# Another order of the stages in a prompt section of a two-branch decoder layer

**Trace summary.** The page is one execution under the profiler, slowest core; times in us unless marked ns, Lnnn a source line. Parts: engine busy times, 40 slices in busy tenths (PEclk is TensorE's granted clock), DMA queues, the critical chain, the costliest instruction groups (busy, mean ns, idle before and its releaser), DMA issues.

```text
span 1440.5 us, 44976 instructions; the slowest of 8 cores (1414.0 to 1440.5 us)
## 1 busy us (share of the span) xinstructions
PE 1138.3 (79%) x16184; PEld 930.5 (65%) x16232; DVE 940.1 (65%) x1904; ACT 774.2 (54%) x1583; POOL 195.6 (14%) x323
## 2 busy tenths in 40 slices
PE   7993366655543568899999989999989998989976
PEld 7992245444421456677777767777777777877865
DVE  0011145456633378879879878887988987888764
ACT  1000011321231686878777677678778777866552
POOL 0010014224400001020020002002101002002000
PEclk9995685656667889899999999999999999998979
DMA  8999826564414735256556475575565653764555
GB/s 216 216 219 136 167 66 101 101 109 89 118 37 153 251 104 161 69 178 206 179 198 199 144 240 164 161 216 172 181 198 191 199 191 137 206 198 129 177 158 188
DMA packets 134832, 234.89 MB, mean 163 GB/s; under 512 B 43002, under 2 KB 44347, under 8 KB 134060
## 3 DMA queue, kind: packets, MB, share of 16 engines
q1 hardware_dynamic: 130720, 210.68, 47.7%
q0 software_dynamic: 1152, 18.12, 9.4%
q10 hardware_dynamic: 2748, 3.21, 0.8%
HBM read 236.37 MB, written 31.85 MB: 186 GB/s over the span
## 4 chain that ended last, share of the span: by engine, by line
PE 52%; DVE 19%; issue 10%; DMA 8%; ACT 8%; SPq 2%; DVEq 1%; POOL 0%; ACTq 0%; another core or an unknown queue 0%; POOLq 0%
PE pv L184 34%; PE pa L184 17%; DMA sb_stg<-wblk 3%; DMA sb_wr<-wblk 2%; DVE sb_acc L176 2%; DVE sb_nd L166 2%; SPq L1598 2%; ACT L193 1%; DMA sb_wf<-w_ada 1%; DVE sb_gt L176 1%; ACT sb_junk L193 1%; ACT sb_thz L193 1%; DVE pv L166 1%; DVE sb_oB L166 1%; DMA sb_XY<-n 1%
## 5 line engine op out<-in xcount | busy, mean ns | idle before, releaser
L184 PE MATMUL pv<-sb_hTp,sb_wr 128*128 128x256 bf16 x1760 | 224.0, 284 | 9.1 <-DVE sb_Cm L166 2.0
L184 PEld LDWEIGHTS pv<-sb_hTp,sb_wr 128*128 128x128 bf16 x1760 | 173.1, 102 | 39.6 <-issue 10.9
L184 PE MATMUL pa<-sb_hTp,sb_wr 128*128 128x256 bf16 x1376 | 170.5, 280 | 5.0 <-DMA sb_wr<-wblk 4.3
L184 PEld LDWEIGHTS pa<-sb_hTp,sb_wr 128*128 128x128 bf16 x1376 | 133.3, 100 | 25.8 <-issue 5.4
L193 ACT ACT_TABLE_LOAD x78 | 100.1, 1283 | 34.7 <-PE pa L184 17.9
L176 DVE SCALAR_TENSOR_TENSOR sb_acc<-sb_QKr,sb_pconv,sb_acc 128x256 f32<-128x256 f32 x192 | 84.5, 481 | 11.3 <-DVE sb_bv L166 1.2
L184 PE MATMUL pv<-sb_sT,sb_wf 128*128 128x17 f32 x384 | 82.4, 375 | 2.8 <-DMA sb_wf<-w_ada 2.0
L184 PEld LDWEIGHTS pv<-sb_sT,sb_wf 128*128 128x128 f32 x384 | 82.3, 333 | 3.0 <-issue 3.0
L166 DVE TENSOR_TENSOR sb_TT<-sb_TT,pv 128x256 bf16<-128x256 bf16 x128 | 53.9, 421 | 30.3 <-PE pv L184 12.3
L193 ACT ACTIVATE sb_NN<-pa 128x512 bf16<-128x512 f32 (+1 forms) x119 | 66.2, 563 | 2.5 <-PE pa L184 2.4
L184 PE MATMUL pv<-sb_wr,sb_mg 128*128 128x256 bf16 x512 | 61.3, 281 | 2.9 <-DVE sb_mg L166 2.3
(11 more groups left out here) (565 smaller groups left out, 2814.9 us busy)
## 6 DMA issues: line engine op xcount, KB each, us to landing
sb_wr<-wblk SPq DMA_DIRECT2D x272, 512.0 KB, 4.5
wblk<-wblk_in POOLq DMA_DIRECT2D x34, 512.0 KB, 12.7
sb_stg<-wblk SPq DMA_DIRECT2D x34, 512.0 KB, 7.8
sb_wf<-w_ada SPq DMA_DIRECT2D x24, 512.0 KB, 9.1
sb_xh<-xall SPq DMA_DIRECT2D x16, 512.0 KB, 7.0
sb_xp<-xall SPq DMA_DIRECT2D x16, 512.0 KB, 4.7
y<-sb_xp SPq DMA_DIRECT2D x16, 512.0 KB, 2.9
sb_HsR<-S SPq DMA_DIRECT2D x8, 256.0 KB, 11.6
```

The source lines that it names most:

```text
L184: return pe.matmul(out, lhsT=lhsT, rhs=rhs, start=start, stop=stop, skip_group_check=True)
```

**Timings so far.**

| | before |
|---|---|
| time, median of 3 runs | 1441.63 us (1441.16 to 1455.43) |
| span of the profiled execution | 1440.5 us (slowest core; cores 1414.0 to 1440.5) |
| TensorE matmul busy | 1138.3 us (79%), 16184 instructions |
| VectorE busy | 940.1 us (65%), 1904 |
| ScalarE busy | 774.2 us (54%), 1583, of it 78 table loads 100.1 us |
| GpSimd busy | 195.6 us (14%), 323 |
| chain that ended last | TensorE 52%, VectorE 19%, issue 10%, DMA 8%, ScalarE 8% |

**Computes.**

```python
h = rmsnorm(x, g_norm) * (1.0 + ada_scale[:, None]) + ada_shift[:, None]
p = h @ w_in
p_shift, z_a, qk_pre, v_b, o_b, i_b, f_b, z_b, gl_a, gl_b = split_cols(p, IN_SIZES)
...
def step(S, inp):                      # RWKV-7, a scan over the tokens, 8 heads of 64
    rt, dt, kt, vt, kkt, at = inp
    sk = jnp.einsum('bhij,bhj->bhi', S, kkt)
    S = (S * dt[:, :, None, :] - sk[..., :, None] * (kkt * at)[..., None, :]
         + vt[..., :, None] * kt[..., None, :])
    return S, jnp.einsum('bhij,bhj->bhi', S, rt)
...
y_a, S_T = rwkv7_mix(r, k, v, wl, al, S0, ...)
out_a = (y_a * jax.nn.silu(z_a.astype(f32))).astype(x.dtype)
...
hb, C_T, n_T, m_T = mlstm_chunkwise(hds(q_b), hds(k_b), hds(v_b), i_pre, logf, C0, n0, m0)
out_b = (jax.nn.sigmoid(o_b.astype(f32)) * hb * jax.nn.silu(z_b.astype(f32))).astype(x.dtype)
merged = jax.nn.sigmoid(gl_a) * (out_a @ w_up_a) + jax.nn.sigmoid(gl_b) * (out_b @ w_up_b)
x = x + ada_gate[:, None] * (merged @ w_out)
```

**Change tried.** The list `SECTION` has the same stages in another order, with 52 changes between wide and 64x64 products in a section where there were 68. Some items stand in the next section instead (`Y:-3`, `A:-2:1`, `T:-1:4`) or in an earlier one (`norm:2`, `za:0:1`, `mn:0:1`, `md:0:1`, `mf:0:1`), so the order now begins with section -2, and VectorE waits for the last reader of the gate `za` before it writes it.

```diff
--- before.py
+++ after.py
@@ -1705,16 +1705,16 @@
 
 CHUNKED = ("A", "L", "T", "W", "U", "H", "Y")
 SECTION = """
-norm:1 za:-1:1 md:-1:1 U:-2 T:-1:5 mf:-1:1 qk:0:1 og:0:0 A:0:0 L:-1:5 ii:0 mn:-1:1 H:-2 A:-1:1 A:-1:3 T:-1:6 L:0:1 mb:-1:1
-head:1:2 head:1:1 zb:0:0 head:1:0 L:0:2 og:0:1 A:-1:4 head:1:3 ct:0:1 A:1:0 mu:-1:1 qk:0:2 cm:0:1 W:-1 m4:-1:1 T:0:2 wl:1 L:1:1
-ix:0 v:0 L:0:3 ct:0:2 ig:0 cm:0:2 U:-1 rkv:1:0:0 A:0:1 L:1:2 qk:0:3 T:0:3 T:1:2 bon:0:1 Y:-2 L:0:4 sg:1:0 L:1:3 A:0:4 ct:0:3 id:0
-A:0:2 T:1:3 T:0:4 H:-1 L:0:5 zb:0:1 L:1:4 Y:-1 A:1:4 T:1:4 W:0 ip:0 T:0:5 sqy:-1:0 A:0:3 cm:0:3 m5:-1:1 rkv:1:0:1 A:1:3 T:1:5
-sqy:-1:1 var:-1:0 rkv:1:0:2 pre1:1:0 if2:0 T:0:6 L:1:5 var:-1:1 post2:-1:0 A:2:0 sq:1:0 gl:-1:0:0 mE:0:0:0 T:1:6 za:0:0 post2:-1:1
-mw:0:0 gl:-1:0:1 mE:0:0:1 qk:1:0 mS:0:0 mk:0:0 kk:1:0 tk:1:0 ep:1:0 ct:1:0 gl:-1:1:0 U:0 gl:-1:1:1 up:-1:0 mn:0:0 A:1:2 pre2:1:0
-mu:0:0 up:-1:1 A:2:2 gl:-1:2:1 mc:0:0 pre3:1:0 md:0:0 L:2:1 mf:0:0 H:0 rkv:1:1:1 rkv:1:1:2 sg:1:1 gl:-1:2:0 pre1:1:1 sq:1:1 T:2:2
-m4:0:0 rkv:1:1:0 L:2:2 bon:1:0 mE:0:1:0 A:3:0 W:1 kk:1:1 mb:0:0 L:2:3 tk:1:1 mk:0:1 up:-1:2 L:3:1 U:1 T:2:3 pre2:1:1 Y:0 gl:-1:3:0
-ep:1:1 gl:-1:3:1 T:2:4 mw:0:1 up:-1:3 A:1:1 L:3:2 L:2:4 T:3:2 A:2:3 A:2:4 mE:0:1:1 H:1 L:3:3 L:2:5 T:2:5 T:3:3 mS:0:1 cm:1:0
-out:-1:0 m5:0:0 A:2:1 out:-1:1 Y:1 A:3:2 W:2 T:2:6 T:3:4 pre3:1:1 fin:-1 mc:0:1 if:1 L:3:4
+og:0:0 A:0:0 T:-1:4 L:-1:4 U:-2 ii:0 A:-2:1 A:-2:3 qk:0:1 T:-1:5 Y:-3 A:-1:4 H:-2 L:-1:5 zb:0:0 A:0:1 mu:-1:1 L:0:1 head:1:2
+T:-1:6 A:-1:1 head:1:1 W:-1 A:-1:3 head:1:0 og:0:1 ct:0:1 Y:-2 A:0:4 U:-1 A:1:0 qk:0:2 cm:0:1 T:0:2 bon:0:1 m4:-1:1 L:1:1 ix:0
+head:1:3 v:0 L:1:2 ct:0:2 ig:0 wl:1 id:0 L:0:2 T:1:2 mb:-1:1 A:1:2 cm:0:2 H:-1 L:1:3 qk:0:3 A:0:2 ip:0 T:0:3 if2:0 Y:-1 T:1:3
+A:1:4 L:0:3 L:1:4 mE:0:0:0 sqy:-1:0 L:0:4 ct:0:3 T:1:4 T:0:4 L:1:5 W:0 A:1:3 zb:0:1 A:2:2 L:0:5 T:0:5 A:0:3 m5:-1:1 rkv:1:0:0
+T:1:5 sqy:-1:1 var:-1:0 cm:0:3 rkv:1:0:1 mE:0:0:1 T:0:6 A:2:0 mw:0:0 var:-1:1 post2:-1:0 za:0:0 sg:1:0 pre1:1:0 post2:-1:1
+gl:-1:0:0 sq:1:0 mS:0:0 rkv:1:0:2 qk:1:0 gl:-1:0:1 mk:0:0 U:0 kk:1:0 mc:0:0 tk:1:0 ep:1:0 gl:-1:1:0 gl:-1:1:1 ct:1:0 up:-1:0
+mn:0:0 mu:0:0 pre2:1:0 up:-1:1 pre3:1:0 mk:0:1 T:1:6 H:0 L:2:1 gl:-1:2:1 rkv:1:1:1 rkv:1:1:2 sg:1:1 gl:-1:2:0 bon:1:0 T:2:2 sq:1:1
+A:3:0 L:2:2 mc:0:1 pre1:1:1 rkv:1:1:0 md:0:0 W:1 A:3:2 T:2:3 L:3:1 L:2:3 kk:1:1 up:-1:2 mw:0:1 A:1:1 tk:1:1 L:2:4 U:1 T:2:4 T:3:2
+pre2:1:1 gl:-1:3:1 gl:-1:3:0 up:-1:3 mE:0:1:0 mf:0:0 m4:0:0 ep:1:1 mE:0:1:1 T:2:5 Y:0 H:1 A:2:4 out:-1:0 mS:0:1 out:-1:1 m5:0:0
+L:2:5 L:3:2 T:3:3 T:2:6 fin:-1 pre3:1:1 norm:2 L:3:3 if:1 W:2 cm:1:0 za:0:1 mb:0:0 md:0:1 mf:0:1 mn:0:1
 """.split()
 
 
@@ -1732,7 +1732,7 @@
 def stage_order():
 
     order = []
-    for s in range(-1, NS + 1):
+    for s in range(-2, NS + 1):
         order += section_stages(s)
     last = order.index(("Y", 4 * NS - 1))
     return order[:last + 1] + [("states",)] + order[last + 1:]
@@ -2751,6 +2751,8 @@
     v, m, V, QV = k.nc.vector, k.m, k.V, k.QV
     pb = v2(QV.take(v))
     v.wait_ge(*m.at("za", "p", s, pr))
+    if s:
+        v.wait_ge(*m.at("OA", "p", s - 1, pr))
     stt(v, k.zs[:, 2 * pr:2 * pr + 2, :], k.thz[:], 1.0, pb, ALU.add, ALU.mult).then_inc(*V.frees(QV))
```

**Outcome.** Run time went down by 0.59%.

The ratio of the changed kernel to the kernel before, from 20 runs of each, is 0.9941 (95% interval 0.9923 to 0.9959): 0.59% faster, 8.5 us of 1441.6 us. It leaves out the slow runs, four of the changed kernel's 20, in which the cores of one die had a granted clock of 0.76 to 0.84 and the time was 1457 to 1515 us. The medians of all 20 are 1437.19 us after and 1445.15 us before. The forecast was 1432 us, a gain of 9 to 10 us.

What follows compares the result with a forecast made beforehand. TensorE was taken to bound the eight prompt sections; 128 fewer changes at 0.09 us make 11.5 us, of which 9 to 10 us counted as gained, from 1441.6 us to 1432 us, range 1415 to 1449 us.

Steps and rivals of the forecast that it cites:

- TensorE bounds the sections: Eight prompt sections, from about 560 us: TensorE matmuls busy 90.67 and 94.41 of 100 us, so its savings shorten the end.
- The condition that went with it: Prompt sections: what TensorE no longer spends comes off the end, as long as its idle time doesn't grow.
- The price of 0.09 us a change: TensorE, prompt sections: mean of 0.07 us going into 64x64 products and 0.11 us going out; 128 changes make 11.5 us.
- 1.5 to 2.5 of 11.5 us hide in waits: TensorE, prompt sections: some of the 11.5 us now hides in waits, so 9 to 10 us counted as gained.
- the first and last section may move by 1 or 2 us: First and last prompt sections: may move by 1 or 2 us either way.
- VectorE's added wait before it writes the gate `za` costs nothing: VectorE, before the gate za: the added wait costs nothing, since what it waits for is long done there.
- The strongest way to a slower kernel: Prompt sections: closer 64x64 products await each other's eviction, TensorE idles; 3 us lost per section gives 1454 us; slower by over 1%: 0.17.

**Why the prediction was right, and where it was off.**

The main cause of the outcome: the new order has 118 fewer changes between wide (128x128) and narrow (64x64) products, counted by stages (136, product by product), each costs TensorE about 0.1 us, and 0.06 to 0.09 us of it reaches the end, because TensorE bounds the prompt sections. 118 x 0.064 to 0.090 us is 7.6 to 10.6 us, and 136 of them 8.7 to 12.2 us; measured were 8.5 us. It is shown by the kernel that put 128 changes back into the new order without moving a stage, as pairs of small products inside wide projections: it took 1.0027 of the kernel before, where the new order alone took 0.9941. What else the new order changed is shown to add up to little, and not why.

Point by point:

- That TensorE bounds the sections, so that what it no longer spends comes off the end: right. The pairs of narrow products put into wide projections of the old order took 24.5 us more at the end than the same pairs put into narrow stages.
- The condition that went with it, that TensorE's idle time doesn't grow: not met. In five whole sections (from the first output projection of the first section to that of the sixth) recorded idle time rose from 32.8 to 41.4 us, as much as the whole gain.
- The price of 0.09 us a change, from a few starts in the timeline (0.07 us in, 0.11 us out): right in size, 0.097 us in the five sections. The way to it was lucky: the 0.11 us rests on two narrow blocks that follow each other by 0.26 us, while the median over 114 such places is 0.35 us, which would have given 0.02 us.
- That 1.5 to 2.5 of 11.5 us hide in waits: of the right size, within what the runs can tell. In the old order 0.064 us (0.045 to 0.083) of 0.097 us came through, in the new one 0.090 us (0.06 to 0.12). And the count wasn't 128: it is 118 by stages and 136 by products.
- That the first and last section may move by 1 or 2 us: the end moved by more. The stretch from the seventh to the eighth section's output projection grew from 57.1 to 60.6 us.
- That VectorE's added wait before it writes the gate `za` costs nothing, since what it waits for is long done: the reason holds for half of the writes. In the trace after, on every core, one write of a section starts 0.1 us behind the end of the last reader, VectorE's own product, and the other over 40 us behind. The wait itself can be about 0.1 us on an engine that doesn't bound the sections; no run leaves it out.
- The strongest way to a slower kernel, narrow stages that wait for each other's eviction where a wide product used to fill the time: real, and it decides whether such an order pays. The old order with 12 fewer changes a section (16 by stages), made by eight small moves, took 1.0055 of the kernel before, with 2.5 us more idle time in five sections; with six of these moves, which left the narrow stage `W` just behind the stage `A:-1:4` whose eviction it needs, it took 1.0112, with 9.3 us more. The new order avoided this on the whole: its waits for engines fell from 26.9 to 21.1 us in five sections (idle less "issue", the kind that waits for no engine).

What the prediction didn't have: the new order pays 14.4 us more of another wait ("issue", 5.8 to 20.3 us in five sections), and gets more than the price of the changes elsewhere. TensorE's time outside recorded idle fell by (569.2 - 32.8) - (560.3 - 41.4) = 17.5 us, where 90 changes (by products) at 0.097 us make 8.7 us. In these five sections TensorE also spent less time at 1.2 GHz, 31.6 and not 44.0 us, worth up to 6.2 us, but the new order can't be credited with that: from 560 us to the first output projection it spent 21.3 us there and not 7.5 us, and from 560 us to the last product the times at 1.2 GHz are alike, 79.6 us before and 81.5 us after. Over that whole stretch the sum is plainer, means over the cores: TensorE outside recorded idle 17.5 us less, where 136 changes at 0.097 us make 13.2 us, and recorded idle 9.9 us more, a gain of 7.6 us. That the other 4.3 us and what hides of the price nearly cancel the added idle time is luck: it is why a forecast from the changes alone, with a condition that wasn't met, came close. Where the 4.3 us come from stays open. And in one kernel the price doesn't come out: the old order with eight moves has 88 fewer changes by products, and its TensorE time outside idle over the same stretch is 2.8 us higher and not 8.5 us lower.

**What to carry to other kernels.**

When the engine that bounds a kernel pays for changing its kind of work, multiply the count by the price of one change read from starts in the timeline, and check that price with do-nothing work that adds changes and moves nothing, against a control that adds the work and no changes. Count the changes by the products and not by the names of stages: here two kinds of stage held both kinds of product. A lower count alone isn't a gain: here one move that saved 0.2 us cost 1.2 us, because the moved stage came too close behind the eviction it needs. So count the changes and the distances together, and measure the whole order.

**What the runs showed of the hardware that wasn't expected.**

TensorE stopped for up to 3 us in the middle of narrow stages, and the signs point to its supply of instructions. This is the changed kernel's TensorE on core 1; the wait falls inside one stage of 16 products on one operand, with no engine named:

```profile
971.80 0.39 PE L184 MATMUL pv<-sb_g,sb_sel3b 72*128 72x128 bf16 x4
972.12 0.28 PE L184 MATMUL pa<-sb_NN 64*64 64x64 bf16 x6
975.52 0.48 PE L184 MATMUL pa<-sb_NN 64*64 64x64 bf16 x10 [3.12 <-issue]
975.89 0.76 PE L184 MATMUL pv<-sb_TT,sb_NN 64*64 64x64 bf16 x16
```

Busy time by engine there (then granted clock, share of the DMA engines, GB/s):

```profile
970.00:972.00 2.00, 1.97 (x77) 1.67 (x75) 1.64 (x7) 1.86 (x5) 1.47 (x4) 1.00 1.04 418
972.00:974.00 2.00, 0.40 (x10) 0.21 (x8) 1.79 (x3) 1.97 (x6) 1.72 (x3) 1.00 1.03 400
974.00:976.00 2.00, 0.48 (x15) 0.48 (x16) 1.90 (x3) 0.19 (x1) 1.72 (x3) 0.86 0.35 128
976.00:978.00 2.00, 1.81 (x57) 1.68 (x55) 1.83 (x3) 1.10 (x2) 1.00 (x2) 0.50 0.03 10
```

The DMA engines move 400 GB/s and more as the pause begins, and behind it the granted clock falls to half (0.50). The changed kernel has 70 such pauses of over 0.8 us on its eight cores in the five sections, 66 of them in front of a 64x64 product; the kernel before has 18. All 70 end 1.2 to 1.8 us after a packet of the DMA queue q8, the larger of the two queues of kind "instruction", has landed (median 1.42 us). Both kernels have 592 such packets there, one in some 7.6 us on a core, so that 70 of 70 so close behind one is no chance, but most packets are followed by no pause. In the 2.5 us before the 70 packets the other queues moved 349 GB/s in the median, before the rest 188 GB/s. So TensorE probably waited for its instructions, which came late while the DMA engines were full; no run varied that, and why the new order has more of these pauses stays open. The Trainium skill gives, in "Advanced Engine Details and Errata", ISA Cache, lines of 16 KB or 256 instructions; the page of the profile after agrees with the size, 2.28 MB in 139 packets, 16.4 KB each:

```profile
q8 instruction: 139, 2.28, 0.6%
```

VectorE's convolution step ran slower beside GpSimd. Its 192 instructions take 481 ns in the mean before and 575 ns after, on the slowest core. Most stay at their length, and some reach 1372 ns (shortest, median and longest, in ns, before and then after):

```profile
L176 DVE SCALAR_TENSOR_TENSOR sb_acc<-sb_QKr,sb_pconv,sb_acc x192: 475/482/488, 496.5 to 1316.1; 128x256 f32<-128x256 f32 x192
```

```profile
L176 DVE SCALAR_TENSOR_TENSOR sb_acc<-sb_QKr,sb_pconv,sb_acc x192: 472/484/1372, 502.8 to 1310.9; 128x256 f32<-128x256 f32 x192
```

From 972.10 us on, six of them took 5.31 us, while GpSimd worked on the gates of the mLSTM:

```profile
972.10 5.31 DVE L176 SCALAR_TENSOR_TENSOR sb_acc<-sb_QKr,sb_pconv,sb_acc 128x256 f32<-128x256 f32 x6
```

```profile
973.20 1.14 POOL L166 TENSOR_TENSOR sb_gx<-sb_gx,sb_g 8x512 f32<-8x512 f32 x1
```

On all eight cores of the changed kernel 344 of these instructions ran beside one of GpSimd, for more than half of their time, and took 899 ns in the mean; the other 1192 ran beside none, and none of them took over 489 ns. In the kernel before none of the 1536 ran beside GpSimd, and none took over 489 ns. The new order brought the two together, and that is the 18 us by which these instructions' busy time grew on the slowest core. The Trainium skill says in "GPSIMD Engine Reference", Specifications, that GpSimd's interfaces to SBUF are shared with VectorE, with contention for instructions that have two SBUF inputs; the instruction here has two, and the trace agrees, at 899 instead of 481 ns.
